# The seven sub-products of the paired gate-and-up projections: another variant of the scheme, two f tiles in flight, and 18 instead of 11 f tiles of the first stage

### What does this kernel compute?

```python
D_MODEL, D_FF = 1024, 2816

def swiglu(x, w_gate, w_up, w_down):
    return (jax.nn.silu(x @ w_gate) * (x @ w_up)) @ w_down

def layer_forward(x, conv_buf, lru_h, pool_buf, mem_k, mem_v, pos0, p):
    x = x + 0.5 * swiglu(rmsnorm(x, p['ffn1_norm']), p['ffn1_w_gate'], p['ffn1_w_up'], p['ffn1_w_down'])
    h = rmsnorm(x, p['mix_norm'])
    proj = h @ p['w_in']                       # then RG-LRU and pooling groups, and w_out
    ...
    x = x + cross_attend(rmsnorm(x, p['xattn_norm']), mem_k, mem_v, p['xattn_wq'], p['xattn_wo'])
    x = x + 0.5 * swiglu(rmsnorm(x, p['ffn2_norm']), p['ffn2_w_gate'], p['ffn2_w_up'], p['ffn2_w_down'])
    return x, conv_buf, lru_h, pool_buf

# and, once, from the memory tokens
def mem_kv(mem, g, wk, wv):
    m = rmsnorm(mem, g)
    ...
```

### What does the change do?

Each f tile of a pair still has seven sub-products of 4 matmuls. Their operands and their order are others. With the quarters of the weights w11, w12 (gate) w21, w22 (up) and of the inputs b11, b12, b21, b22, four sums of weights and four of inputs are made, two of each from another sum. The product w11 b11 is common to all four outputs. It is made first in PSUM bank "a" and copied out, products 6, 7 and 4 are then accumulated in the same bank one after the other, and what the bank holds after 1, 6 and 7 is copied or added out in between. Products 5 and then 3 share bank "e"; product 2 has bank "c". A product that goes on in a bank waits for the copy or sum that reads the bank before it. VectorE has five operations of 512 columns for an f tile after the products (seven before) and four weight sums of 512 columns (before, three instructions of 1024, 512 and 1024 columns); ScalarE has three copies and two silu (before, two and two). Even and odd f tiles are two strands, so that two f tiles can be under way. SEVEN for the first stage becomes 4 to 21, so f tiles 15 to 21 are moved from 32 matmuls to 28 there. The memory tokens' tiles move from the scratch R to the half of x that blocks B0 and B1 later fill; the sums of the first stage move from there to R. So the load of B0 and B1 now waits for the end of the memory work, and the mixer of block A0 gets R only after the last f tile of the first stage. The slab of an f tile is given back after product 4, which was the fifth of the seven and is now the last.

```diff
--- before.py
+++ after.py
 ASCOME = ("F1A0", "ZB1b")
-SEVEN = {("f1", "A"): range(4, 15), ("f2", "B"): range(2, 22)}
+SEVEN = {("f1", "A"): range(4, 22), ("f2", "B"): range(2, 22)}
+USE = {1: 5, 2: 6, 3: 7, 4: 3}
 WHOLE = ("F1A0", "ZB1a", "ZB1b", "ZS")
 SLAB = 2048
 
@@ -155,22 +160,25 @@
     C.sCV, C.sTA, C.sMU = (r(5120 + 512 * i, 512) for i in range(3))
     C.sTI = r(6656, 512)
     C.sDL, C.sCB = rb(7168, 512), rb(7424, 512)
-    C.memT = r(0, 2048).rearrange("p (c m) -> p c m", c=8)
-    C.mT = rb(2048, 2048).rearrange("p (c m) -> p c m", c=8)
-    C.msq = rb(3072, 2048).rearrange("p (c m) -> p c m", c=8)
-    C.kst = r(4096, 2048).rearrange("p (c m) -> p c m", c=8)
-    C.kT, C.vT = (rb(1024 * i, 2048).rearrange("p (c m) -> p c m", c=8) for i in range(2))
+    half = lambda off, n: C.xT[:, 8192 + off:8192 + off + n]
+    halfb = lambda off, n: half(off, n // 2).bitcast(BF16)
+    C.memT = half(0, 2048).rearrange("p (c m) -> p c m", c=8)
+    C.mT = halfb(2048, 2048).rearrange("p (c m) -> p c m", c=8)
+    C.msq = halfb(3072, 2048).rearrange("p (c m) -> p c m", c=8)
+    C.kst = half(4096, 2048).rearrange("p (c m) -> p c m", c=8)
+    C.kT, C.vT = (halfb(1024 * i, 2048).rearrange("p (c m) -> p c m", c=8) for i in range(2))
     def quarter(t):
         return t.bitcast(BF16).rearrange("p (k t) -> p k t", k=4)
 
-    x = lambda off, n: C.xT[:, off:off + n]
-    flat = lambda t: t[:].rearrange("p c t -> p (c t)").bitcast(F32)
-    C.sums = {("f1", "A"): [quarter(x(12288 + 1024 * i, 1024)) for i in range(4)] + [quarter(x(8192, 1024))],
-              ("f2", "B"): [quarter(r(1024 * i, 1024)) for i in range(5)]}
-    C.wsum = {("f1", "A"): [x(9216 + 1280 * i, 1280).bitcast(BF16) for i in range(2)],
-              ("f2", "B"): [r(5120 + 1280 * i, 1280).bitcast(BF16) for i in range(2)]}
-    C.stage = [C.RS[:, 512 * i:512 * i + 512] for i in range(4)] + [flat(C.qS), flat(C.oS), x(11776, 512)]
-    C.fold = [rb(o, 2048).rearrange("p (c m) -> p c m", c=8) for o in (3072, 6144)]
+    flat = lambda t: t[:].bitcast(F32)
+    even = lambda t: t.rearrange("p (c t) -> p c t", c=8)
+    C.sums = {("f1", "A"): [quarter(r(1024 * i, 1024)) for i in range(4)],
+              ("f2", "B"): [quarter(r(1024 * i, 1024)) for i in range(4)]}
+    C.wsum = {("f1", "A"): [r(4096 + 256 * i, 256).bitcast(BF16) for i in range(8)],
+              ("f2", "B"): [r(4096 + 256 * i, 256).bitcast(BF16) for i in range(12)]}
+    C.stage = {("f1", "A"): [even(r(6144 + 512 * i, 512)) for i in range(3)] + [even(C.RS[:, 512 * i:512 * i + 512]) for i in range(3)] + [flat(C.qS), flat(C.oS)],
+               ("f2", "B"): [even(C.RS[:, 512 * i:512 * i + 512]) for i in range(4)] + [flat(C.qS), flat(C.oS), even(r(7168, 512))]}
+    C.fold = [halfb(o, 2048).rearrange("p (c m) -> p c m", c=8) for o in (3072, 6144)]
 
     sems = ["full%d" % b for b in range(8)] + ["free%d" % b for b in range(8)]
@@ -411,41 +429,42 @@
         dw = w[:, 0:2 * nf * 128].rearrange("p (d f c) -> p d f c", d=2, f=nf)
         self.group(ps[:, 0:W], [(dw[:, d % 2, f, :], C.a[:, f, f0:f0 + W]) for f in range(nf)]).then_inc(*self.filled(slot, "dnh", F, t, b, half, d))
 
-    def product(self, F, t, fl, m, key, wi, slot, pair):
-
-        C, b0, b1 = self.C, pair[0], pair[1]
-        w = self.slab(key)
-        f = THIRDS[t][0] + fl
-        c0, c1 = FCOL[b0], FCOL[b1]
-        low, high = (lambda c, k: C.hF[:, k, c:c + 512]), (lambda c, k: C.hF[:, 4 + k, c:c + 512])
-        total = lambda i: (lambda k: C.sums[F][i][:, k, :])
-        sums = lambda i: C.wsum[F][wi][:, 512 * i:512 * i + 512]
-        if m == 2:
-            self.pe.wait_ge(*self.ev("wsum", F, f))
-            left, right = sums(0), lambda k: low(c0, k)
+    def product(self, F, t, fl, m, key, slot, pair):
+
+        C, f = self.C, THIRDS[t][0] + fl
+        c0, c1 = FCOL[pair[0]], FCOL[pair[1]]
+        b11, b21, b22 = C.hF[:, 0:4, c0:c0 + 512], C.hF[:, 4:8, c0:c0 + 512], C.hF[:, 4:8, c1:c1 + 512]
+        w = lambda i: self.weight(F, f, i, key)
+        if m == 1:
+            self.slab(key)
+            left, right, seen = w(11), b11, ("h", pair[2], 3)
+        elif m == 2:
+            left, right, seen = w(12), b21, ("h", pair[2], 3)
+        elif m == 3:
+            left, right, seen = w(4), b22, ("h", pair[3], 3)
+            self.pe.wait_ge(*self.ev("wsum", F, f, 4))
+            self.pe.wait_ge(*self.ev("kept", F, t, fl, 5))
+        elif m == 4:
+            left, right, seen = w(22), self.total(F, 4), ("hsum", F, 4)
+            self.pe.wait_ge(*self.ev("c22", F, t, fl))
         elif m == 5:
-            left, right = sums(1), lambda k: high(c1, k)
-        elif m == 3:
-            left, right = w[:, 1024:1536], total(3)
-        elif m == 1:
-            left, right = sums(4), total(0)
-        elif m == 4:
-            left, right = w[:, 512:1024], total(4)
-            self.pe.wait_ge(*self.ev("kept", F, t, fl, 2))
+            left, right, seen = w(1), self.total(F, 1), ("hsum", F, 1)
+            self.pe.wait_ge(*self.ev("wsum", F, f, 1))
         elif m == 6:
-            left, right = sums(2), total(1)
-            self.pe.wait_ge(*self.ev("c12", F, t, fl))
+            left, right, seen = w(2), self.total(F, 2), ("hsum", F, 2)
+            self.pe.wait_ge(*self.ev("wsum", F, f, 2))
+            self.pe.wait_ge(*self.ev("kept", F, t, fl, 1))
         else:
-            left, right = sums(3), total(2)
-            self.pe.wait_ge(*self.ev("kept", F, t, fl, 5))
+            left, right, seen = w(3), self.total(F, 3), ("hsum", F, 3)
+            self.pe.wait_ge(*self.ev("wsum", F, f, 3))
+            self.pe.wait_ge(*self.ev("kept", F, t, fl, 6))
         if f == SEVEN[F][0]:
-            self.pe.wait_ge(*self.ev(*{2: ("h", pair[2], 3), 5: ("h", pair[3], 3), 3: ("hsum", F, 3), 1: ("hsum", F, 0),
-                                       4: ("hsum", F, 4), 6: ("hsum", F, 1), 7: ("hsum", F, 2)}[m]))
-        more = m in (4, 6, 7)
-        ps = C.psb[slot[0]] if more else self.room(slot)
+            self.pe.wait_ge(*self.ev(*seen))
+        fresh = m in (1, 2, 5)
+        ps = self.room(slot) if fresh else C.psb[slot[0]]
         for k in range(4):
-            ins = self.pe.matmul(ps[:, :], left[:, 128 * k:128 * k + 128], right(k), start=(k == 0 and not more), stop=(k == 3), skip_group_check=more)
-        if more or m == 1:
+            ins = self.pe.matmul(ps[:, :], left[:, 128 * k:128 * k + 128], right[:, k, :], start=(k == 0 and fresh), stop=(k == 3), skip_group_check=not fresh)
+        if m in (2, 3, 4):
             ins.then_inc(*self.filled(slot, "m", F, t, fl, m))
         else:
             ins.then_inc(*self.up("part", "m", F, t, fl, m))
@@ -686,19 +705,19 @@
         e.wait_ge(*self.ev("m", F, t, fl, m))
         for k in fr:
             e.wait_ge(*self.ev(*k))
-        e.copy(C.stage[tile], C.psb[slot[0]][:, :]).then_inc(*self.up("copied", "kept", F, t, fl, m))
+        e.copy(C.stage[F][tile], eight(C.psb[slot[0]][:, :])).then_inc(*self.up("copied", "kept", F, t, fl, m))
 
     def silu_first(self, F, t, fl, slot, tile, fr):
         C, e = self.C, self.act
-        e.wait_ge(*self.ev("shared", F, t, fl))
+        e.wait_ge(*self.full(slot))
         for k in fr:
             e.wait_ge(*self.ev(*k))
-        e.activation(C.stage[tile], C.psb[slot[0]][:, :], AF.Silu).then_inc(*self.taken(slot, "silu", F, t, fl, 0))
+        e.activation(C.stage[F][tile], eight(C.psb[slot[0]][:, :]), AF.Silu).then_inc(*self.taken(slot, "silu", F, t, fl, 0))
 
     def silu_second(self, F, t, fl, tile):
         C, e = self.C, self.act
         e.wait_ge(*self.ev("c22", F, t, fl))
-        e.activation(C.stage[tile], C.stage[tile], AF.Silu).then_inc(*self.up("silu", "silu", F, t, fl, 1))
+        e.activation(C.stage[F][tile], C.stage[F][tile], AF.Silu).then_inc(*self.up("silu", "silu", F, t, fl, 1))
 
     def square_a(self, nid, b, c, sq, keys):
         C, e, W = self.C, self.act, WIDTH[b]
@@ -947,17 +966,16 @@
         e.wait_ge(*self.full(slot))
         e.tensor_tensor(C.a[:, fl, f0:f0 + W], C.sgt[i][:, 0:W], C.psb[slot[0]][:, 0:W], ALU.mult).then_inc(*self.taken(slot, "a", F, t, fl, b))
 
-    def weight_sums(self, F, f, key, wi, fr):
-
-        C, e = self.C, self.dve
-        w, out = C.slabs[self.T.slabs[key][0]], C.wsum[F][wi]
+    def weight_sum(self, F, f, i, key, fr):
+
+        e = self.dve
         e.wait_ge(*self.ev("slab", key))
         for k in fr:
             e.wait_ge(*self.ev(*k))
-        half = w.rearrange("p (a h c) -> p a h c", a=2, h=2)
-        e.tensor_tensor(out[:, 0:1024].rearrange("p (a c) -> p a c", a=2), half[:, :, 0, :], half[:, :, 1, :], ALU.add)
-        e.tensor_tensor(out[:, 2048:2560], w[:, 1024:1536], w[:, 512:1024], ALU.add)
-        e.tensor_tensor(out[:, 1024:2048], w[:, 0:1024], w[:, 1024:2048], ALU.subtract).then_inc(*self.up("wsum", "wsum", F, f))
```

(262 more changed lines are left out.)

3 lines of the change are left out of this document (1 added, 2 removed).

### What did one profiled run look like?

How to read it: one execution, slowest core, us unless ns; L and a number is a source line. 1 busy time by engine, 2 the same in 40 slices (tenths; PEclk the granted TensorE clock), 3 DMA queues, 4 the chain that set the end, 5 groups by cost and what they waited for, 6 DMA issues and landing times.

```text
span 1332.9 us, 25159 instructions; the slowest of 8 cores (1326.0 to 1332.9 us)
## 1 busy us (share of the span) xinstructions
PE 1303.4 (98%) x7856; PEld 678.2 (51%) x7856; DVE 873.2 (66%) x1654; ACT 600.8 (45%) x1068; POOL 147.6 (11%) x311
## 2 busy tenths in 40 slices
PE   7999999999999999999999999999999999999995
PEld 2456655545446444555544456444554445555554
DVE  5685574467655766557677556757645688786777
ACT  3341550434864287434638725485344353031324
POOL 1111110001011100101010111111112000000000
PEclk8999999999999999999999999999999999999998
DMA  7899997527545654279697987979689854744203
GB/s 192 162 164 180 182 179 153 135 48 108 99 99 117 120 97 84 63 159 154 111 142 128 145 166 164 165 135 151 140 165 155 142 95 79 189 76 75 43 1 143
DMA packets 49326, 170.07 MB, mean 128 GB/s; under 512 B 5680, under 2 KB 9776, under 8 KB 48176
## 3 DMA queue, kind: packets, MB, share of 16 engines
q0 software_dynamic: 39600, 141.97, 62.3%
q1 hardware_dynamic: 9600, 26.50, 5.7%
HBM read 277.75 MB, written 15.87 MB: 220 GB/s over the span
## 4 chain that ended last, share of the span: by engine, by line
PE 94%; DMA 3%; DVE 1%; ACT 0%; issue 0%; SPq 0%; DVEq 0%; ACTq 0%; POOLq 0%
PE psb L353 49%; PE psb L402 23%; PE psb L447 14%; PE psb L576 4%; DMA xT<-x 2%; PE psb L374 2%; DVE xT L1062 1%; DMA R<-mem 1%; PE psb L619 1%; DMA slab<-f1gu 1%; PE psb L462 0%; PE psb L646 0%; PE psb L632 0%; DVE R L1069 0%; ACT R L722 0%
## 5 line engine op out<-in xcount | busy, mean ns | idle before, releaser
L353 PE MATMUL psb<-hF,slab 128*128 128x512 bf16 (+1 forms) x2368 | 426.8, 337 | 4.9 <-DMA slab<-f1gu 4.9
L402 PE MATMUL psb<-a,slab 128*128 128x512 bf16 (+1 forms) x1704 | 320.9, 346 | 0.0
L353 PEld LDWEIGHTS psb<-hF,slab 128*128 128x128 bf16 x2368 | 206.7, 98 | 213.4 <-issue 22.1
L402 PEld LDWEIGHTS psb<-a,slab 128*128 128x128 bf16 x1704 | 151.2, 98 | 154.5 <-issue 3.6
L1021 DVE SCALAR_TENSOR_TENSOR xT<-psb,xT 128x512 f32<-128x512 f32 (+1 forms) x232 | 138.0, 605 | 95.5 <-PE psb L402 94.0
L948 DVE TENSOR_TENSOR a<-sgt,psb 128x512 bf16<-128x512 f32 (+1 forms) x158 | 89.4, 573 | 125.2 <-PE psb L353 80.9
L681 ACT ACTIVATE sgt<-psb 128x512 f32<-128x512 f32 (+1 forms) x158 | 78.6, 506 | 173.2 <-PE psb L353 155.3
L353 PE MATMUL psb<-hM,slab 128*128 128x512 bf16 x384 | 84.8, 379 | 0.0
L681 ACT ACT_TABLE_LOAD x46 | 59.0, 1283 | 30.0 <-PE psb L353 20.5
L707 ACT ACTIVATE hM<-xT 128x512 bf16<-128x512 f32 (+1 forms) x68 | 37.5, 586 | 52.7 <-DVE xT L1021 44.8
L353 PEld LDWEIGHTS psb<-hM,slab 128*128 128x128 bf16 x384 | 37.5, 98 | 45.2
(11 more groups left out here) (254 smaller groups left out, 1662.4 us busy)
## 6 DMA issues: line engine op xcount, KB each, us to landing
...
```

The lines of the kernel that those rows point to most:

```text
L353: ins = self.pe.matmul(out, l, r, start=(i == 0), stop=(i == len(pairs) - 1))
L402: ins = self.pe.matmul(ps[:, 0:W], dw[:, d % 2, f, :], C.a[:, f, f0:f0 + W], start=(f == 0), stop=(f == nf - 1))
```

### What were the times without the change?

| what | before |
|---|---|
| time, median of 3 runs | 1334.46 us |
| the profiled execution's own time | 1334.44 us |
| its span, slowest core | 1332.9 us |
| spans of the 8 cores | 1326.0 to 1332.9 us |
| TensorE (PE) busy | 1303.4 us, 98% |
| VectorE (DVE) busy | 873.2 us, 66% |
| ScalarE (ACT) busy | 600.8 us, 45% |
| share of the chain that ended last | PE 94%, DMA 3%, DVE 1% |
| bytes moved by DMA | 170.07 MB, mean 128 GB/s |

### What happened to the run time?

New time over old: 1.0031, so close to no change.

| | before | after |
|---|---|---|
| time, median | 1335.76 us (10 runs) | 1338.66 us (10 runs) |
| ratio, with its 95% interval | 1 | 1.0031 [1.0021, 1.0041] |
| last matmul starts, mean of the 8 cores | 1313.7 us | 1321.2 us |
| from there to the end of the core | 15.3 us | 11.2 us |

The account below looks back on a forecast made before the run. The prediction took TensorE to bound the kernel where the change acts. It summed 1334.5 - 6.0 (matmuls) - 0.5 (lighter VectorE load) + 1.5 (leak of the longer chain) = 1329.5 us, range 1323 to 1336 us.

Parts of the forecast that it names:

- 28 matmuls fewer: First stage: 4 matmuls less in each of 7 f tiles, at 0.216 us each, taking 6.0 us off the path.
- gaps between TensorE's matmuls: The longer run of dependent products leaks at the ends of thirds, counted as 1.5 us back.
- a lighter load raising TensorE's rate: Last stage: two VectorE operations fewer per f tile might give at most 2 to 3 us; counted as 0.5 us.
- the chain: Per f tile, product 1, copy, 6, copy, 7, sum, 4, silu, product of the pair: some 7 to 8 us.
- two f tiles in flight: Two f tiles under way, with the sample block and down products, should cover the dependent steps except for 1.5 us.
- The named way to a slower kernel: Three banks per f tile exceed five held: 0.8 us over 38 f tiles, 30 us, about 1359 us; over 2% slower 0.03.
- The 0.216 us for a matmul of 512 columns: TensorE's full-clock pace, counted by columns: 216 ns in the first stage, 217 ns in the last.
- The late loads of B0 and B1: Moved memory tiles delay the B loads by a few us, well ahead of their stage; no term in the sum.
- the slabs held longer: Slabs held to the last product cost little, as the DMA share is 0.67 and 0.43 there.
- an engine that nothing waits for: VectorE, busy 144 of 180 us in the last stage, was held to be off the path.

### Why was the prediction wrong?

The forecast was 1329.5 us, a gain of 5 us, with a range of 1323 to 1336 us. The kernel came out at 1338.66 us against 1335.76 us of before, ratio 1.0031 [1.0021, 1.0041]. TensorE's gaps in this account are the distances between the starts of its matmuls beyond their pace, summed after the first 70 us:

| term | forecast | measured |
|---|---|---|
| 28 matmuls fewer, 0.216 us each | -6.0 us | -6.0 us |
| gaps between TensorE's matmuls | +1.5 us | +12.6 us (6.9 to 19.5) |
| VectorE | -0.5 us, a lighter load raising TensorE's rate | -4.1 us, behind the last matmul (15.3 to 11.2) |
| sum | -5.0 us | +2.5 us |

The runs say some +4 us (0.31%). Of the 1.6 us that the terms leave open, about 1 us lies in the first 70 us, which the gaps do not count; the rest was not taken apart.

**The main cause: TensorE waits inside the chain of sub-products.** The new variant lets bank "a" go through products 1, 6, 7 and 4, and each after the first must wait until ScalarE or VectorE has read the bank. The sum after product 7 takes VectorE 0.69 us, with the ways there and back 1.18 us from the end of product 7's matmuls at their pace; the planner put only product 3's four matmuls (0.86 us) in between, and product 4 lost 0.31 us, in 14 of the last stage's 20 f tiles. Product 7 lost 0.15 to 0.18 us behind the copy of product 6, where one product of the next f tile (0.86 us) stood against a way of 1.04 us. Together 14.4 us stand ahead of products 7 and 4, where the kernel before had 2.3 us ahead of all its sub-products after the first 70 us (2.0 us of it one wait at its first product 6). The proof is the kernel in which only the planner's idea of when these results are ready was moved by 0.3 us: the same instructions in another order took 0.9958 [0.9941, 0.9974] of the kernel before, its gaps fell from 19.5 to 9.2 us and its last matmul came 10.4 us earlier.

**The step that failed.** The prediction saw the chain, reckoned it at 7 to 8 us, longer than the 6.0 us of an f tile's matmuls, and then let "two f tiles in flight" and the other blocks' work cover it but for 1.5 us. The gaps grew by 12.6 us instead. (Its own terms, four products of 0.86 us and four steps of 0.7 us, add up to 6.2 us and not to 7 or 8; but what failed is the cover, not this length.) That the strands are two does not say that enough of the other one's work stands in each place: at product 4, where the trace shows the dearest wait, nothing of the other f tile stood in between, and at product 7 a single product did. Which work stands between two dependent products is set by the planner's rule of choice (lowest f tile among what can start within 0.15 us), and that rule accepts each wait that looks short. Once accepted in 24 to 30 f tiles, waits of mostly 0.15 to 0.31 us, with one of 2.0 us, are 14 us.

**The named way to a slower kernel was not the way.** The prediction named the bank limit, two f tiles of three banks each against five, and priced it at 30 us. With the same limit of five and three banks per f tile, the reordered kernel has no wait ahead of product 4, so the banks did not stand in the way.

**What was right.** The 0.216 us for a matmul of 512 columns holds in every kernel of this study, and so does the 6.0 us of work. The late loads of B0 and B1 did not show as a main cost: the old variant with 18 f tiles and the same moved tiles and loads took 0.9984 [0.9973, 0.9994] of the kernel before. Nor did the slabs held longer, which that kernel doesn't have: in the reordered kernel, which does, no gap above 0.1 us after the first 70 us stands behind a slab.

**What was mis-sized besides.** First, the seven more f tiles: with the old variant they are worth 2 us and not 6.0, since TensorE's gaps grow from 6.9 to 10.7 us with them. Those gaps are spread (down products of the first stage, product 6 in the last stage, mixer work in the third), and what in the new plan makes each was not taken apart. Second, VectorE was called an engine that nothing waits for, so that doing less on it could win at most a little on TensorE's rate. In the changed kernel TensorE does wait for it, at product 4. And behind the last matmul VectorE sets the end: it scales the last results without a pause, a store follows, and from the last matmul to the end it was 15.3 us with the old variant and 11.2 us with the new one in every kernel run, whether TensorE had waits or not. With 11 f tiles and the waits taken away, the new variant took 0.9962 [0.9946, 0.9978] of the kernel before, with as many matmuls. The lighter load (VectorE busy 118 instead of 144 us between 1100 and 1280 us) does not explain this directly, since VectorE was not behind with its work: in the 21 us up to 1311 us, just before the last matmul, it was busy 14.8 us in the kernel before. The trace shows another order: the kernel before finishes the sample block's norm at 1300.3 us and a prompt block's at 1308.2 us, so that 7 wide pieces (512 columns) are left for the end; the new variant finishes the prompt block first, and 5 narrow ones (128 columns) are left. What made the planner choose so, and what that order is worth by itself, is not shown.
